# The first weight panel of the up-projection loaded ahead of two modulation panels, and the first two units begun between these

**Profile.** One profiled execution on the slowest core, in us unless ns is written; L12 is line 12 of the kernel. 1 busy time (PEld: TensorE's weight loads), 2 busy tenths in 40 slices (PEclk: granted clock), 3 DMA queues, 4 the chain that ended last, 5 costly groups with the idle time before them and its releaser, 6 DMA issues. The chain is left out here.

```text
span 1338.9 us, 22662 instructions
## 1 busy us (share of the span) xinstructions
PE 1272.0 (95%) x9096; PEld 1157.1 (86%) x9096; DVE 768.1 (57%) x1340; ACT 617.7 (46%) x1066; POOL 215.4 (16%) x377
## 2 busy tenths in 40 slices
PE   6899999998999999989999999999999999999997
PEld 3799999997997776668998888888989979999997
DVE  1644445336885565655379786865665565545433
ACT  3433333334667554644355664554652343333443
POOL 3100000001540321211024242321500010000010
PEclk9899999998999999999999999999999989999999
DMA  9957677785443688893764355473436465544551
GB/s 301 265 182 230 221 221 212 224 235 179 127 127 127 199 273 291 290 282 106 203 196 128 119 173 167 134 213 114 126 94 189 142 205 158 154 137 131 152 149 42
DMA packets 258862, 241.56 MB, mean 180 GB/s; under 512 B 8607, under 2 KB 242479, under 8 KB 258710
## 3 DMA queue, kind: packets, MB, share of 16 engines
q1 hardware_dynamic: 249262, 211.03, 52.0%
q0 software_dynamic: 9024, 28.91, 6.3%
q10 hardware_dynamic: 472, 0.17, 0.1%
HBM read 209.88 MB, written 30.21 MB: 179 GB/s over the span
## 5 line engine op out<-in xcount | busy, mean ns | idle before, releaser
L2113 DVE TENSOR_TENSOR w_lo<-ring,w_hi 128x1024 fp32r<-128x1024 f32 (+1 forms) x264 | 336.8, 1277 | 421.1 <-ACT w_hi L1541 420.6
L1541 ACT ACTIVATE w_hi<-ring 128x1024 fp32r<-128x1024 f32 (+1 forms) x264 | 289.3, 1097 | 532.3 <-PE bank L826 526.2
L826 PE MATMUL bank<-u_hi,w_hi 128*128 128x320 f32 x1536 | 275.4, 323 | 9.6 <-ACT u_hi L1566 5.1
L826 PEld LDWEIGHTS bank<-u_hi,w_hi 128*128 128x128 f32 x1536 | 238.2, 193 | 28.3 <-issue 19.5
L826 PE MATMUL bank<-u_lo,w_hi 128*128 128x320 f32 x1536 | 257.6, 310 | 0.0
L826 PE MATMUL bank<-u_hi,w_lo 128*128 128x320 f32 x1536 | 257.0, 310 | 0.1
L826 PEld LDWEIGHTS bank<-u_lo,w_hi 128*128 128x128 f32 x1536 | 234.8, 189 | 0.0
L826 PEld LDWEIGHTS bank<-u_hi,w_lo 128*128 128x128 f32 x1536 | 233.7, 188 | 0.6 <-DVE w_lo L2113 0.4
L628 POOL TENSOR_TENSOR arena<-arena 128x320 f32<-128x320 f32 x24 | 21.0, 874 | 611.8 <-ACT arena L1553 598.8
L823 PE MATMUL aux<-ident,arena 128*128 128x128 f32 (+6 forms) x404 | 61.8, 278 | 17.3 <-ACT arena L1598 8.7
L826 PE MATMUL bank<-arena 32*128 32x128 f32 (+5 forms) x536 | 57.5, 376 | 15.1 <-DMA arena<-in_state_mlstm_C 7.9
(11 more groups left out here) (363 smaller groups left out, 1513.0 us busy)
## 6 DMA issues: line engine op xcount, KB each, us to landing
ring<-in_w_in SPq DMA_DIRECT2D x52, 1024.0 KB, 5.4
ring<-in_ff_w SPq DMA_DIRECT2D x44, 1024.0 KB, 5.5
ring<-in_ada_w SPq DMA_DIRECT2D x36, 1024.0 KB, 7.4
ring<-in_ff_w SPq DMA_DIRECT2D x32, 704.0 KB, 4.9
arena<-in_state_mlstm_C SPq DMA_DIRECT2D x32, 512.0 KB, 5.6
out_s_C<-arena POOLq DMA_DIRECT2D x32, 512.0 KB, 5.7
ring<-in_w_pa SPq DMA_DIRECT2D x8, 1024.0 KB, 8.1
arena<-in_state_ssm SPq DMA_DIRECT2D x32, 256.0 KB, 4.3
```

The costliest lines, as they stand in the source:

```text
L826: return nc.tensor.matmul(dst, lhs, rhs, start=first, stop=last)
L1541: nc.scalar.activation(w_hi[v.split_no % 2][:, 0:v.kc, :], panel_part(v), ACT.Copy).then_inc(S["hi_done"], 1)
L2113: V.tensor_tensor(w_lo[r][:, 0:v.kc, :], panel_part(v), w_hi[r][:, 0:v.kc, :].bitcast(FP32), ALU.subtract)\
```

**Starting point.**

| what | value |
| --- | --- |
| median of 3 runs | 1338.71 us (1338.21 to 1343.4) |
| the profiled execution | 1340.6 us, its span 1338.9 us |
| PE busy, of the span | 1272.0 us (95%) |
| DVE, ACT, POOL busy | 57%, 46%, 16% |
| last modulation panel on PE | 34.20 us, 1.07 us for sixteen matmuls |
| DVE's reciprocal of the root | 31.91 us, 2.15 us |
| last pair of `u` tiles, from DVE's column sum to the end of ACT's sample copy | 40.69 to 43.36 us |
| PE busy from 35 to 40 us | 1.40 us of 5.00 |

**Computes.**

```python
mod = jax.nn.silu(c) @ p['ada_w'] + p['ada_b']
sh1, sc1, g1, sh2, sc2, g2, sh3, sc3, g3 = jnp.split(mod, N_MOD, axis=-1)
u = _modulate(_rmsnorm(x, p['norm_ff1']), sh1, sc1)      # xn * (1 + scale) + shift
x = x + 0.5 * g1[:, None, :] * _swiglu(u, p['ff1_w1'], p['ff1_w3'], p['ff1_w2'])
...                                                       # mLSTM, SSD, merge, second FFN
```

**Change tried.** The panel of the first two up-projection units goes ahead of the modulation panels 6 and 7 in the ring. TensorE transposes modulation row 5 ahead of panel 6, takes tiles 0 to 5 of `w_hi` with `u_hi` for both units behind panel 6, tiles 0 to 5 of `w_hi` with `u_lo` behind panel 7, then the transposes of rows 6 and 7, then the rest; the closing matmuls of the two units follow each other. ScalarE and VectorE get the matching order.

```diff
--- before.py
+++ after.py
@@ -32,6 +32,8 @@
 SAMPLE_ORDER = (0, 4, 1, 5, 2, 6, 3, 7)
 IN_OFF = {"q": 0, "k": 1024, "v": 2048, "mo": 4096, "if": 6144, "z": 6152, "xbc": 8200, "dt": 11272, "ga": 11304, "gb": 12328}
 ADA_HEAD, ADA_GAP2, ADA_GAP3 = (4, 0, 5, 1, 6, 2, 7, 3), range(29, 32), range(33, 36)
+PANELS_AHEAD = {("ada", ADA_HEAD[6]): "up1"}
+FRONT = 6
 ADA_AFTER_UP = dict(zip((3, 7, 11, 13, 15, 17, 21, 23, 27, 29, 31, 35, 37, 39, 41), range(8, 23)))
 ADA_AFTER_DOWN = {2 * a + 1: 23 + a for a in range(6)}
 ADA_AFTER_OUT = {3: 32}
@@ -94,11 +96,14 @@
         panel_at, bank_at = {}, {}
         bank, uses = 3, [0] * 4
         for name, q in order:
+            if (name, q) in PANELS_AHEAD:
+                panel_at[PANELS_AHEAD[name, q], 0] = len(self.panels)
+                self.panels.append([])
             tiles, parts, kc, per_panel, split = self.SHAPES[name]
             u = Unit(name, q, tiles, parts, kc, split)
             u.n, u.done = len(self.units), len(self.units) + 1
             u.j, u.new_panel = q % per_panel, q % per_panel == 0
-            if u.new_panel:
+            if u.new_panel and (name, q // per_panel) not in panel_at:
                 panel_at[name, q // per_panel] = len(self.panels)
                 self.panels.append([])
             u.panel = panel_at[name, q // per_panel]
@@ -555,9 +560,8 @@
 
             states_before = {("xbc", 2): (0, 1, 2, 3), ("z", 2): (4, 5), ("xbc", 12): (6,), ("xbc", 14): (7,), ("z", 6): (8, 9),
                              ("gb", 0): (10,), ("gb", 2): (11,), ("z", 10): (12, 13), ("z", 12): (14,), ("z", 14): (15,)}
-            for u in units:
-                if not u.new_panel:
-                    continue
+            for panel in st.panels:
+                u = panel[0]
                 if (u.name, u.q) == ("xbc", 2):
                     sp_.wait_ge(unit_done, st.at["pa", 2 * KD - 1].done)
                 for n in states_before.get((u.name, u.q), ()):
@@ -926,16 +930,51 @@
             pe.wait_ge(S["c_ready"], 2)
             pe.wait_ge(S["small_made"], 2)
 
+            first_two = [st.at["up1", 0], st.at["up1", 1]]
+
+            def front_high(u, first, end):
+
+                if first == 0:
+                    pe.wait_ge(bank_free[u.bank], u.uses)
+                    pe.wait_ge(S["hi_done"], u.split_no + 1)
+                for kc in range(first, end):
+                    pe.wait_ge(S["u_hi_ready"], high_at(0, kc))
+                    mm(bank_of(u), w_hi[u.split_no % 2][:, kc, :], u_hi[:, kc, :], kc == 0, False)
+
+            def front_low(first, end):
+
+                for kc in range(first, end):
+                    pe.wait_ge(S["u_lo_ready"], low_at(0, kc))
+                    for u in first_two:
+                        ins = mm(bank_of(u), w_hi[u.split_no % 2][:, kc, :], u_lo[:, kc, :], False, kc == KD - 1)
+                        if kc == KD - 1:
+                            ins.then_inc(unit_done, 1)
+
+            def front_weights_low(u, first, end):
+
+                pe.wait_ge(S["lo_done"], u.split_no + 1)
+                for kc in range(first, end):
+                    mm(bank_of(u), w_lo[u.split_no % 2][:, kc, :], u_hi[:, kc, :], False, False)
+
             for i, a in enumerate(ADA_HEAD):
                 u = st.at["ada", a]
+                if i == 6:
+                    mod_columns(st.at["ada", ADA_HEAD[5]])
                 ada(u)
+                if i == 6:
+                    for v in first_two:
+                        front_high(v, 0, FRONT)
+                if i == 7:
+                    front_low(0, FRONT)
                 if a == ADA_HEAD[0]:
                     pe.wait_ge(S["packs_in"], 11 * 16)
                     turn(aux[0][:, 0:104], pk[0:104, 0, :], 104)
                     turn(aux[0][:, 104:216], pk[0:112, 1, :], 112)
                     turn(aux[0][:, 216:336], pk[0:120, 2, :], 120).then_inc(S["packs_turned"], 1)
-                if i > 0:
+                if i > 0 and i != 6:
                     mod_columns(st.at["ada", ADA_HEAD[i - 1]])
+                if i == 7:
+                    mod_columns(u)
                 if i == 1 or i == 2:
                     for kc in range(4 * (i - 1), 4 * i):
                         turn_x(kc)
@@ -943,7 +982,13 @@
                     pe.wait_ge(S["x_read"], KD)
                     sum_squares_most(0)
                     sum_squares_last(0)
-            mod_columns(st.at["ada", ADA_HEAD[-1]])
+            for v in first_two:
+                front_weights_low(v, 0, FRONT)
+            for v in first_two:
+                front_high(v, FRONT, KD)
+            for v in first_two:
+                front_weights_low(v, FRONT, KD)
+            front_low(FRONT, KD)
 
             def late_transposes(q):
                 if q == 5:
@@ -969,9 +1014,7 @@
                 if u.name == "ada":
                     ada(u)
                 else:
-                    if u.q == 0:
-                        dense_two((u, st.at["up1", 1]), 0)
-                    elif u.q > 1:
+                    if u.q > 1:
                         dense(u)
                     late_transposes(u.q)
                 if before and before.name == "ada":
@@ -1614,11 +1657,13 @@
                     load_root()
                 if i == 3:
                     root(0)
-                if i >= 5:
-                    first_norm_high(i - 5)
-            high_ahead(st.at["ada", ADA_HEAD[-1]], st.at["up1", 0])
+                if i == 4:
+                    first_norm_high(0)
+                if i == 5:
+                    first_norm_high(1)
+                    first_norm_high(2)
+                    high_ahead(st.at["ada", ADA_HEAD[-1]])
             first_norm_high(3)
-            high_ahead(st.at["ada", ADA_HEAD[-1]])
 
             def up(u, before):
                 k, j = divmod(u.q, 2)
@@ -2207,20 +2252,19 @@
                 mod_add(st.at["ada", ADA_HEAD[i]])
             dve.wait_ge(S["x_read"], KD)
             inverse_root(0)
+            first_norm(0)
+            first_norm(1)
             mod_add(st.at["ada", ADA_HEAD[4]])
-            first_norm(0)
+            first_norm_low(0)
             mod_add(st.at["ada", ADA_HEAD[5]])
-            first_norm(1)
             first_norm(2)
+            first_norm_low(1)
+            first_norm_low(2)
+            low_ahead(st.at["ada", ADA_HEAD[-1]])
             mod_add(st.at["ada", ADA_HEAD[6]])
-            first_norm_low(0)
             mod_add(st.at["ada", ADA_HEAD[7]])
             first_norm(3)
-            first_norm_low(1)
-            first_norm_low(2)
-            low_ahead(st.at["ada", ADA_HEAD[-1]], st.at["up1", 0])
             first_norm_low(3)
-            low_ahead(st.at["ada", ADA_HEAD[-1]])
 
             before = None
             for u in st.range(("up1", 0), ("up1", 2 * KF - 1)):
```

**After the run.** The edit hardly moved the run time (+0.32%).

The changed kernel takes 1342.33 us against 1338.51 us (medians of 20 runs each); the ratio is 1.0032, 95% interval 1.0021 to 1.0042. One of the 20 runs of before took 2048.47 us and is left out of the ratio. The changed kernel is slower by 0.3%, about 4 us.

What follows compares the result with a forecast made beforehand. At the front TensorE is bound by what other engines hand it; from the first rounding near 42.4 us the steps reach 51.4, then 54.2, and the third unit starts near 55.4 instead of 51.11: 4.3 us lost, 1343.0 us, range 1339.0 to 1346.5.

Steps and rivals of the forecast that it cites:

- No real gain, 4.3 us lost, 1343.0 us: Front: third unit starts near 55.4 us instead of 51.11, and the 4.3 us stay; within 0.5% had chance 0.80.
- The gate does not open earlier: ScalarE's first rounding of the first two units' weights ends near 42.4 us, against 41.4 us before.
- the first pair was to come 0.8 us earlier: ScalarE: pair 0 of u tiles comes some 0.8 us earlier, at about 36.7 us; modulation row 5 is copied behind it.
- Twelve high matmuls at half clock, 3.5 us: TensorE, first two units, once the first weights are rounded: twelve high matmuls at half clock take 3.5 us.
- The last pair comes late, a wait of 1.0 us: Last pair runs 2.7 to 2.8 us through VectorE, GpSimd and ScalarE, so TensorE waits another 1.0 us.
- Two transposes, 0.8 us: TensorE, behind the twelve low matmuls: two transposes, which start the last pair, take 0.8 us.
- the twelve matmuls with `w_lo` and the last twelve: TensorE, first two units: twelve with the weights' low part take 1.8 us; the last twelve end near 54.2 us.
- Both units end together, so the third unit's rounding lies open: Ahead of the third unit: its rounding, 1.06 us, hidden under the second unit before, lies open.
- The weights' earlier load buys nothing: Front: the first units' weights lie ready long before ScalarE rounds them, so loading them earlier gains nothing.
- The clock staying at half through the low parts, the way to clearly slower: TensorE's low parts at half clock: another 3.5 us, for 1346.5 us; slower by over 0.5% had chance 0.17.

**Why the prediction was right.**

The main cause: TensorE stands idle at the front until ScalarE has rounded the weights of the first two units of the up-projection (called the gate here). The change opens this gate 1.14 us later than before, and puts the last modulation panel, and the transposes that start the last pair of `u` tiles, behind it, although TensorE could take that panel while it waits. The time from the sum-of-squares matmuls to the third unit of the up-projection grew by 4.51 us, from 22.29 to 26.80 us. Of these, 2.14 us are the panel itself (1.00 us) and TensorE's wait for the last pair (1.14 us); the later gate is 1.14 us, the rounding of the third unit's weights, which nothing covers any more since both units end together, 1.02 us, and the rest 0.21 us.

With only that panel moved back into the idle stretch, and its transposes right behind the first high matmuls (`w_hi` with `u_hi`), the stretch took 22.72 us, and the kernel 1336.59 us against 1338.54 before, ratio 0.9983 (0.9966 to 1.0000), where the whole change had 1.0032 (1.0021 to 1.0042). The stretch accounts for 4.1 of the 5.7 us between 1342.33 and 1336.59; the rest is not explained. And not all of the 4.08 us is loss undone: 1.57 us came from a faster clock, which the kernel before did not have there either. The later gate and the open rounding remained, and the stretch is still 0.43 us longer than before; why the kernel isn't slower than before all the same is not explained.

Point by point:

- **No real gain, 4.3 us lost, 1343.0 us.** Measured: 1342.33 us, 3.8 us above the 1338.51 of before; in the traces the stretch grew by 4.51 us. It adds up from the timelines: the first high matmul 1.14 us later (13.80 against 12.66 us behind the sum of squares), the panel 1.00 us, its transposes and those of the row before 0.36, the wait for the last pair 1.14, the wait for the third unit's rounding 1.15 against 0.13, and the 48 matmuls of the two units 0.15 us less. (The high ones take 0.48 us less, since twelve and not sixteen run at half clock; the others, in more pieces, 0.33 us more.) The path is the forecast one. That the size agrees to 0.2 us is in part luck: terms that were off cancelled in part, as told below, and with the ring's order put back alone the same stretch took 27.79 us, because the clock came back later.
- **The gate does not open earlier, because ScalarE rounds the weights behind the third pair of `u` tiles, and that waits for modulation row 5.** Right: 1.0 us later was forecast, 1.14 came. With the roundings put ahead of the third pair they started 8.39 us behind ScalarE's root instead of 11.31, without a wait for data, and the first high matmul came 2.66 us earlier. One step on the way was too large: the first pair was to come 0.8 us earlier and came 0.35 us earlier (ScalarE's copy of its sample part began 8.03 us behind the sum of squares, at 36.00 us, against 8.38 before).
- **Twelve high matmuls at half clock, 3.5 us.** Right: 3.47 us, the granted clock 0.50 from 40 to 45 us.
- **The last pair comes late, a wait of 1.0 us.** Right: 1.14 us; it vanished when the panel moved.
- **Two transposes, 0.8 us.** Too large: 0.36 us from their start to the next matmuls'. The 0.44 us too many made up for more than half of what was too small elsewhere: the gate and the wait for the last pair by 0.2 and 0.14 us, and the twelve matmuls with `w_lo` and the last twelve, forecast at 1.8 us each, by 0.2 us each (2.00 and 2.02 us).
- **Both units end together, so the third unit's rounding lies open.** Right: TensorE waited 1.15 us where it waited 0.13. With the first unit closed four matmuls ahead the wait was 0.72 us.
- **The weights' earlier load buys nothing.** Right for the changed kernel: with the ring's old order put back alone it took 1342.35 us against 1339.15 before, ratio 1.0029 (1.0013 to 1.0045). It was incomplete: the load has a price, which the prediction did not name. With the new ring order alone, and every engine as before, TensorE waited 3.53 us for the delayed modulation panel, and the stretch took 26.80 us as well. The two losses do not add: in the changed kernel that panel's matmuls stand behind the transposes of modulation row 5, which wait 4.61 us for ScalarE's copy, and no wait for the panel itself shows.
- **The clock staying at half through the low parts, the way to clearly slower.** It did not in the profile of the changed kernel: the twelve low matmuls (`w_hi` with `u_lo`) took 2.02 us. It was half right as a danger: with the ring's order put back, and with the first unit closed earlier, the clock came back about a microsecond later.

What the prediction did not see is that the clock can be back before the gate opens. With both modulation panels in one piece ahead of the gate it was at 1.00 from 40 to 41 us, and the twelve high matmuls took 1.90 us, not 3.47, in that one profile. The difference, 1.57 us, is part of the 4.08 us that moving the panel won; nearly all of the rest is the panel itself, 1.00 us, and 1.38 us between the start of the first `w_lo` matmuls and that of the last pair's matmuls, where the wait for the last pair was. With the new ring order alone, where both panels also ran shortly ahead of the gate, it was at 1.00 from 40 to 42 us and the first six high matmuls took 1.11 us; but TensorE then waited 1.06 us for the last pair, and from 44 to 46 us the clock was at 0.50 again.

**What to carry to other kernels.**

Work that is moved into an idle stretch helps only if its own gate opens inside that stretch: follow the in-order queue of the engine that hands over its operand (here ScalarE's: the first pair of tiles, the copy of a modulation row, two more pairs, then the rounding), and not only the landing of the data. A panel that loads earlier in a shared ring of slots takes the slot of the one behind it; ask what that one holds up. Put ahead of the gate what is already there and starts a long chain, here the last modulation panel; it takes its own time off the path, starts its chain and keeps TensorE busy. When two units are merged to end together, look at what was hidden behind the one that used to end first.

**What the runs showed of the hardware.**

The same instructions, 17.27 us behind the sum of squares, met TensorE's clock at either of its two levels: the last modulation panel took 1.07 us in the changed kernel, and 1.94 us both with the ring's order put back and with the first unit closed earlier. TensorE's order up to there is the same in all three. The moment at which the granted clock comes back in a busy stretch thus moved by about a microsecond between these profiles, so a difference of that size in one trace can't be read without the clock. The Trainium skill says in "TensorE: Matmul & The Clock Gate", Part 1 (The HAM clock gate), that the point of the transition varies from run to run of one kernel. The traces here agree, by these 0.87 us, as far as three variants of a kernel can show it.

A weight panel slipped ahead in the busy ring of slots delayed the one behind it: that panel was issued 4.39 us later, counted from the sum of squares, when the next slot came free, and TensorE waited 3.53 us for it, for which it had not waited before. The DMA moved 338 to 349 GB/s meanwhile (32 to 38 us in that run).
